# A query transform in plain fp32, taken from the key weights as they land

### What is the reference?

```python
def diff_attention(h, w_in, w_out, ...):
    u = h @ w_in
    q, k, v, gate = jnp.split(u, [2 * H * dk, 4 * H * dk, 4 * H * dk + DA_WIDTH], axis=-1)
    ...
        s = jnp.einsum('bhmqd,bhmkd->bhmqk', qb, k)      # m: the two maps
        s = s - slopes * dist ; causal mask
        p = jax.nn.softmax(s, axis=-1)
        attn = p[:, :, 0] - lam * p[:, :, 1]
        return jnp.einsum('bhqk,bhkd->bhqd', attn, v)
    ...
    o = rmsnorm(o, subln_g) * (1.0 - lam_init)
    return (o * jax.nn.silu(gate)) @ w_out
# around it:  h = rmsnorm(x, norm_g) * (1 + scale) + shift ;  x = x + gate * y ;  rmsnorm(x, final_g)
```

### What was edited?

The query transposes are copied from PSUM as plain float32 by ScalarE and VectorE, two banks each, and are no longer split. A head's product with the key weights is one plain fp32 matmul of 128 columns, in place of a 256-column and a 128-column fp32r matmul. The key weights are read as they land, from four buffers rather than two, and their splits on ScalarE and on VectorE or GpSimd are gone. A piece takes one PSUM bank rather than two, and VectorE makes its low part in one subtraction rather than in two instructions; from the second unit on the pieces alternate between banks 0 and 1, so that a piece waits only for the one two before it.

```diff
+WK_SLOTS = 4
-UNIT_WORK = (("s", 0), ("g", 0), ("q", 0), ("s", 1), ("s", 2), ("q", 1), ("g", 1), ("s", 3), ("w", 0), ("s", 4), ("q", 2), ("g", 2),
-             ("h", 0), ("s", 5), ("s", 6), ("l", 0), ("q", 3), ("g", 3), ("s", 7), ("w", 1))
+UNIT_WORK = (("s", 0), ("g", 0), ("q", 0), ("s", 1), ("s", 2), ("q", 1), ("g", 1), ("s", 3), ("s", 4), ("q", 2), ("g", 2),
+             ("h", 0), ("s", 5), ("s", 6), ("l", 0), ("q", 3), ("g", 3), ("s", 7))
...
-    wk_raw = [at(f"wk_raw{i}", 20 + 4 * i, [P, H, P]) for i in range(2)]
-    wk = [[at(f"wk_{v}{i}", 28 + 8 * i + 4 * j, [P, H, P], F32R) for j, v in enumerate(("hi", "lo"))] for i in range(2)]
-    qT = at("qT_hi_lo", 44, [P, 2 * H, 2, P], F32R)
-    qt_rest = [at(f"q_tilde_rest{i}", 198 + 2 * i, [P, H // 2, P]) for i in range(2)]
+    wk = [at(f"wk{i}", 20 + 4 * i, [P, H, P]) for i in range(WK_SLOTS)]
+    qT = at("qT", 44, [P, 2 * H, P])
...
     def qt_bank(n):
-        return 2 * (n % 2) if n < 4 else 0
+        return n % 4 if n < 4 else n % 2
...
             def load_wk(n):
-                if n >= 2:
-                    sp.wait_ge(wk_lo_ready, n - 1)
-                sp.dma_start(wk_raw[n % 2][:], w_k[2 * (u // 2) + kk, u % 2]).then_inc(wk_loaded[n % 2], 16)
+                if n >= WK_SLOTS:
+                    sp.wait_ge(qt_ps, 2 * (n - WK_SLOTS + 1))
+                sp.dma_start(wk[n % WK_SLOTS][:], w_k[2 * (u // 2) + kk, u % 2]).then_inc(wk_loaded[n % WK_SLOTS], 16)
...
 @block.scalar
-            def split_wk_hi(n):
-                nc.scalar.activation(wk[n % 2][0][:], wk_raw[n % 2][:], ACT.Copy).then_inc(wk_hi_ready, 1)
...
             take_q(0)
-            split_qT_hi(0)
             take_q(2)
-            split_qT_hi(1)
-            split_wk_hi(1)
-            split_qT_hi(2)
-            split_qT_hi(3)
+            take_qT(0)
+            take_qT(2)
...
 @block.vector
             def take_qt_lo(n):
-                nc.vector.tensor_tensor(rest, qt_ps_view(n, 0), qt_view(n, 0).bitcast(F32), ALU.subtract).then_inc(qt_rest_ready, 1)
-                dve.wait_ge(qt_rest_ready, n + 1)
-                nc.vector.tensor_tensor(qt_view(n, 1), qt_ps_view(n, 1), rest, ALU.add).then_inc(qt_lo_ready, 1)
+                low(qt_view(n, 1), qt_ps_view(n), qt_view(n, 0), qt_lo_ready)
...
-            split_first_wk_lo(0)
             take_q(1)
-            split_qT_lo(0)
             take_q(3)
-            split_qT_lo(1)
-            split_first_wk_lo(1)
-            split_qT_lo(2)
-            split_qT_lo(3)
+            take_qT(1)
+            take_qT(3)
...
 @block.gpsimd
-            def split_wk_lo(n):
-                nc.gpsimd.tensor_tensor(wk[n % 2][1][:], wk_raw[n % 2][:], wk[n % 2][0][:].bitcast(F32), ALU.subtract).then_inc(wk_lo_ready, 1)
...
 @block.tensor
             def q_tilde(n):
-                pe.wait_ge(wk_lo_ready, piece + 1)
+                pe.wait_ge(wk_loaded[piece % WK_SLOTS], 16 * (piece // WK_SLOTS + 1))
                 if n >= 4:
-                    pe.wait_ge(qt_lo_ready, n)
-                elif n >= 2:
-                    pe.wait_ge(qt_lo_ready, n - 1)
+                    pe.wait_ge(qt_lo_ready, max(n - 1, 4))
                 for i in range(H // 2):
...
-                    at0 = qt_bank(n) * BANK + 2 * P * i
-                    to = psB[:, at0:at0 + 2 * P]
-                    nc.tensor.matmul(to, wk[piece % 2][0][:, h, :], qT[:, b, :, :].rearrange("p v q -> p (v q)"), start=True, stop=False)
-                    last = nc.tensor.matmul(to[:, 0:P], wk[piece % 2][1][:, h, :], qT[:, b, 0, :], start=False, stop=True)
+                    at0 = qt_bank(n) * BANK + P * i
+                    last = nc.tensor.matmul(psB[:, at0:at0 + P], wk[piece % WK_SLOTS][:, h, :], qT[:, b, :], start=True, stop=True)
                 last.then_inc(qt_ps, 1)
```

More of the change, by code:

```diff
@@ L229, in build_program @@
     wq_last_loaded = [sem(f"wq_last_loaded{c}") for c in range(CH)]
-    wk_loaded = [sem(f"wk_loaded{i}") for i in range(2)]
+    wk_loaded = [sem(f"wk_loaded{i}") for i in range(WK_SLOTS)]
     wg_loaded = [sem(f"wg_loaded{i}") for i in range(3)]
@@ L246, in build_program @@
     key_ssq_ps, key_ssq_taken, key_ms, key_rstd_ready, diag_ready, rstd_ps, rstd_row_ready = sem("key_ssq_ps"), sem("key_ssq_taken"), sem("key_ms"), sem("key_rstd_ready"), sem("diag_ready"), sem("rstd_ps"), sem("rstd_row_ready")
-    q_by_act, q_by_dve, qT_ps, qT_hi, qT_lo = sem("q_by_act"), sem("q_by_dve"), sem("qT_ps"), sem("qT_hi"), sem("qT_lo")
+    q_by_act, q_by_dve, qT_ps, qT_by_act, qT_by_dve = sem("q_by_act"), sem("q_by_dve"), sem("qT_ps"), sem("qT_by_act"), sem("qT_by_dve")
     q_done = sem("q_done")
-    wk_hi_ready, wk_lo_ready, qt_ps, qt_hi_ready, qt_rest_ready, qt_lo_ready = sem("wk_hi_ready"), sem("wk_lo_ready"), sem("qt_ps"), sem("qt_hi_ready"), sem("qt_rest_ready"), sem("qt_lo_ready")
+    qt_ps, qt_hi_ready, qt_lo_ready = sem("qt_ps"), sem("qt_hi_ready"), sem("qt_lo_ready")
     h_scaled, h_full, h_hi_ready, h_lo_ready = sem("h_scaled"), sem("h_full"), sem("h_hi_ready"), sem("h_lo_ready")
@@ L282, in qt_bank, with qt_ps_view @@
     def qt_bank(n):
-        return 2 * (n % 2) if n < 4 else 0
-    def qt_ps_view(n, part):
-        return bank(psB, qt_bank(n), 2).rearrange("p (h v b q) -> p h v b q", h=H // 2, v=2, b=JB)[:, :, part]
+        return n % 4 if n < 4 else n % 2
+    def qt_ps_view(n):
+        return bank(psB, qt_bank(n)).rearrange("p (h b q) -> p h b q", h=H // 2, b=JB)
     def aT_rows(part, jb, kts):
@@ L316, in in_unit @@
                 yield kind, 2 * (u // 2 + 1) + u % 2
-            elif kind == "w" and u + 2 < UNITS:
-                yield kind, 2 * (u + 2) + i
     with es, nc.Block() as block:
@@ L456, in _ @@
         def _(act):
-            def split_wk_hi(n):
-                act.wait_ge(wk_loaded[n % 2], 16 * (n // 2 + 1))
-                if n >= 2:
-                    act.wait_ge(qt_ps, 2 * (n - 1))
-                nc.scalar.activation(wk[n % 2][0][:], wk_raw[n % 2][:], ACT.Copy).then_inc(wk_hi_ready, 1)
             def take_qt_hi(n):
                 act.wait_ge(qt_ps, n + 1)
-                nc.scalar.activation(qt_view(n, 0), qt_ps_view(n, 0), ACT.Copy).then_inc(qt_hi_ready, 1)
+                nc.scalar.activation(qt_view(n, 0), qt_ps_view(n), ACT.Copy).then_inc(qt_hi_ready, 1)
             def make_h(k):
@@ L593, in _ @@
             split_last_wq_hi(CH - 1)
-            split_wk_hi(0)
             def take_q(c):
@@ L599, in take_q, with take_qT @@
                 nc.scalar.activation(q_n[:, c * BANK:(c + 1) * BANK], bank(psA, c), ACT.Copy, scale=SCALE).then_inc(q_by_act, 1)
-            def split_qT_hi(c):
+            def take_qT(c):
                 act.wait_ge(qT_ps, c + 1)
-                nc.scalar.activation(qT[:, 4 * c:4 * c + 4, 0, :], bank(psB, c).rearrange("p (b q) -> p b q", b=4), ACT.Copy).then_inc(qT_hi, 1)
+                nc.scalar.activation(qT[:, 4 * c:4 * c + 4, :], bank(psB, c).rearrange("p (b q) -> p b q", b=4), ACT.Copy).then_inc(qT_by_act, 1)
             take_q(0)
-            split_qT_hi(0)
             take_q(2)
-            split_qT_hi(1)
-            split_wk_hi(1)
-            split_qT_hi(2)
-            split_qT_hi(3)
+            take_qT(0)
+            take_qT(2)
             take_qt_hi(0)
@@ L617, in _ @@
             take_qt_hi(3)
-            split_wk_hi(2)
             split_wg_hi(0)
             split_wg_hi(1)
-            split_wk_hi(3)
             for u in range(UNITS - 2):
@@ L627, in _ @@
                         take_qt_hi(n)
-                    elif kind == "w":
-                        split_wk_hi(n)
                     elif kind == "h":
@@ L720, in take_qt_lo, with take_qT @@
             def take_qt_lo(n):
-                rest = qt_rest[n % 2][:].rearrange("p h (b q) -> p h b q", b=JB)
                 dve.wait_ge(qt_hi_ready, n + 1)
-                nc.vector.tensor_tensor(rest, qt_ps_view(n, 0), qt_view(n, 0).bitcast(F32), ALU.subtract).then_inc(qt_rest_ready, 1)
-                dve.wait_ge(qt_rest_ready, n + 1)
-                nc.vector.tensor_tensor(qt_view(n, 1), qt_ps_view(n, 1), rest, ALU.add).then_inc(qt_lo_ready, 1)
-            def split_qT_lo(c):
-                dve.wait_ge(qT_hi, c + 1)
-                low(qT[:, 4 * c:4 * c + 4, 1, :], bank(psB, c).rearrange("p (b q) -> p b q", b=4), qT[:, 4 * c:4 * c + 4, 0, :], qT_lo)
+                low(qt_view(n, 1), qt_ps_view(n), qt_view(n, 0), qt_lo_ready)
+            def take_qT(c):
+                dve.wait_ge(qT_ps, c + 1)
+                nc.vector.tensor_copy(qT[:, 4 * c:4 * c + 4, :], bank(psB, c).rearrange("p (b q) -> p b q", b=4)).then_inc(qT_by_dve, 1)
             def split_h_lo(k):
@@ L837, in _ @@
                 split_last_wq_lo(c)
-            def split_first_wk_lo(n):
-                dve.wait_ge(wk_hi_ready, n + 1)
-                low(wk[n][1][:], wk_raw[n][:], wk[n][0][:], wk_lo_ready)
             def take_q(c):
@@ L973, in scale_h @@
```

(17 more changed lines are left out.)

### What does the profiler show before the change?

The page is one execution under the profiler, slowest core; times in us unless marked ns, Lnnn a source line. Parts: engine busy times, 40 slices in busy tenths (PEclk is TensorE's granted clock), DMA queues, the critical chain, the costliest instruction groups (busy, mean ns, idle before and its releaser), DMA issues.

```text
span 758.9 us, 8896 instructions; the slowest of 8 cores (751.7 to 758.9 us)
## 1 busy us (share of the span) xinstructions
PE 624.8 (82%) x3320; PEld 540.1 (71%) x3320; DVE 582.9 (77%) x656; ACT 363.3 (48%) x440; POOL 229.3 (30%) x110
## 2 busy tenths in 40 slices
PE   4434345556899999999999999998899999998983
PEld 2222234434688998999899989887799999996762
DVE  2586758878888778877887887679699777787864
ACT  3524242233644444444444444465755555548652
POOL 0325240000933443444333334314123322243002
PEclk9966566776899999999999999999999999999996
DMA  8999999999553433444444444461599888847792
GB/s 256 350 341 336 326 342 346 345 316 338 167 160 121 138 114 125 132 137 139 139 133 133 138 139 139 139 206 71 194 311 303 254 295 270 301 158 241 255 345 69
DMA packets 36907, 166.22 MB, mean 219 GB/s; under 512 B 4225, under 2 KB 4481, under 8 KB 24193
## 3 DMA queue, kind: packets, MB, share of 16 engines
q1 hardware_dynamic: 36866, 165.67, 67.5%
HBM read 164.60 MB, written 1.05 MB: 218 GB/s over the span
## 4 chain that ended last, share of the span: by engine, by line
PE 59%; DMA 23%; DVE 11%; ACT 5%; issue 2%; POOL 0%; ACTq 0%; SPq 0%; POOLq 0%; DVEq 0%
PE psA L1087 23%; PE psA L1121 13%; DMA ada<-ada_T 11%; DMA xT<-x_T 7%; PE psB L1230 6%; PE psB L1097 6%; PE psB L1071 5%; DMA wv_raw<-w_vo 3%; PE psB L1072 2%; DVE ada L810 2%; DVE wg_lo L718 2%; PE psA L1250 1%; DMA wg_raw<-w_g 1%; PE psA L1131 1%; DVE wo_lo L718 1%
## 5 line engine op out<-in xcount | busy, mean ns | idle before, releaser
L977 POOL TENSOR_TENSOR wk_lo<-wk_raw,wk_hi 128x1024 fp32r<-128x1024 f32 x30 | 77.1, 2571 | 172.1 <-ACT wk_hi L461 172.1
L810 DVE SCALAR_TENSOR_TENSOR ada<-ada,c_row 128x2048 f32<-128x2048 f32 x32 | 85.5, 2672 | 54.2 <-DMA ada<-ada_T 54.2
L1087 PE MATMUL psA<-hT_hi,q_tilde_hi 128*128 128x512 f32 (+5 forms) x384 | 112.8, 348 | 4.7 <-DVE scores L760 3.8
L1087 PE MATMUL psA<-hT_lo,q_tilde_hi 128*128 128x512 f32 (+5 forms) x384 | 111.0, 343 | 0.0
L1087 PE MATMUL psA<-hT_hi,q_tilde_lo 128*128 128x512 f32 (+5 forms) x384 | 110.9, 343 | 0.0
L1146 PE MATMUL psA<-wq_hi,hq_hi 128*128 128x512 f32 x60 | 29.9, 648 | 89.1 <-DVE wq_lo L718 89.1
L763 DVE TENSOR_TENSOR scores<-psA,scores 128x1024 f32<-128x1024 f32 (+3 forms) x96 | 71.3, 753 | 27.0 <-PE psA L1087 27.0
L465 ACT ACTIVATE q_tilde_hi<-psB 128x512 fp32r<-128x512 f32 x64 | 38.3, 599 | 104.2 <-PE psB L1072 104.1
L1146 PEld LDWEIGHTS psA<-wq_hi,hq_hi 128*128 128x128 f32 x60 | 16.7, 308 | 99.4 <-DVE wq_lo L718 86.7
L1087 PEld LDWEIGHTS psA<-hT_hi,q_tilde_hi 128*128 128x128 f32 x384 | 69.3, 191 | 11.7 <-DVE scores L760 4.1
L1087 PEld LDWEIGHTS psA<-hT_lo,q_tilde_hi 128*128 128x128 f32 x384 | 71.2, 190 | 6.3
(11 more groups left out here) (155 smaller groups left out, 1465.1 us busy)
## 6 DMA issues: line engine op xcount, KB each, us to landing
ada<-ada_T SPq DMA_DIRECT2D x32, 1024.0 KB, 15.6
wv_raw<-w_vo SPq DMA_DIRECT2D x32, 1024.0 KB, 7.1
xT<-x_T SPq DMA_DIRECT2D x32, 512.0 KB, 10.4
wk_raw<-w_k SPq DMA_DIRECT2D x32, 512.0 KB, 4.2
wg_raw<-w_g SPq DMA_DIRECT2D x64, 256.0 KB, 2.7
ada_gate<-ada_T SPq DMA_DIRECT2D x16, 1024.0 KB, 7.3
wq_raw<-w_q SPq DMA_DIRECT2D x15, 1024.0 KB, 19.0
x_cols_raw<-x_cols SPq DMA_DIRECT2D x16, 512.0 KB, 8.1
```

The lines of the kernel that those rows point to most:

```text
L810: nc.vector.scalar_tensor_tensor(out=ada[n % 4][:], in0=ada[n % 4][:], scalar=1.0, in1=c_row[:], op0=ALU.mult, op1=ALU.mult, accum_out=mod ...
L977: nc.gpsimd.tensor_tensor(wk[n % 2][1][:], wk_raw[n % 2][:], wk[n % 2][0][:].bitcast(F32), ALU.subtract).then_inc(wk_lo_ready, 1)
L1087: last = nc.tensor.matmul(psA[:, to:to + c1 - c0], qt[m][a][:, kk, jb * P:(jb + 1) * P], hT[(2 * g + kk) % 4][b][:, c0:c1], start=(kk == 0 ...
```

### How fast was the old version?

| what | value |
|---|---|
| time, median of 3 | 764.85 us (763.99 to 765.83) |
| profiled execution: span of its slowest core, its only time listed | 758.9 us |
| spans of the 8 cores | 751.7 to 758.9 us |
| TensorE busy | 624.8 us (82%) |
| VectorE busy | 582.9 us (77%) |
| ScalarE busy | 363.3 us (48%) |
| GpSimd busy | 229.3 us (30%) |
| chain of waits, shares of the span | TensorE 59%, DMA 23%, VectorE 11%, ScalarE 5% |

### What did the forecast say?

The prediction took TensorE's own instructions to bound the steady stretch. It summed 764.85 - 1.0 (product) - 2.3 (waits at the score stage's start) to about 761.5 us, between 757.0 and 765.5 us.

### What happened to the run time?

Run time went down by 1.8%.

The changed kernel takes 751.91 us, beside 765.76 us for the kernel before (medians of 5): 13.9 us less. The ratio is 0.982, with a 95% interval of 0.980 to 0.984. The forecast was 761.5 us with a range down to 757.0 us, so the gain is about four times the forecast one. In some executions one or both dies ran at a lower granted clock (one of these five took 791 us at 0.82 on one die, against 0.91 on the other); the medians are of all executions, the ratios leave such ones out.

A forecast was written before the change was run, and what follows sets the result against it.

The forecast's parts named there:

- What one head costs TensorE: Key-weight product of one head on TensorE: 0.24 us before, about 0.225 us after, counted as -1.0 us in all.
- The forecast price of the new product, 0.225 us: One head's plain fp32 product on TensorE: a quarter of the columns of a 0.9 us product, so about 0.225 us.
- the estimated 3.8 us: Difference between old and new product on TensorE over 256 heads, estimated from the profile rows.
- The cut from 3.8 to 1.0 us: Product on TensorE: a short pass hides its weight load less well, so only -1.0 us of 3.8 us was taken.
- The strongest fear: 128-column passes on TensorE each 0.04 us longer: 20 us over 256 heads, about 782 us; chance of slower 0.10.
- 0.45 us a pass of the forecast: Plain fp32 on TensorE: eight 512-column records take 3.60 us for four products, 0.45 us a pass, 0.9 us a product.
- The step that failed first: Steady stretch, 240 to 300 us: TensorE bounds the kernel, so work taken from the other engines is worth almost nothing.
- The step that failed second: Score stage start: of 5.8 us of TensorE waits 3.5 us is given back, as GpSimd's hT chain stays; -2.3 us.
- 2.3 us were forecast: Gain counted at the start of the score stage: 5.8 us of TensorE waits less 3.5 us given back.

### Why the forecast gain was too small

The gain of 13.9 us came mainly from two things that the forecast priced too low: a wait of TensorE in every unit, which its busy time hid (about 6 us), and VectorE instructions held up by GpSimd's splits of key weights in the first two units (5.6 us, of which a part was given back).

**What one head costs TensorE came out near the forecast, in part by luck.** The forecast took 1.0 us off for replacing a 256-column and a 128-column fp32r matmul by one plain fp32 matmul of 128 columns. The kernel before with this product alone took 765.06 us beside 766.48 us (ratio 0.998, 0.996 to 1.000), 1.5 us less, and a unit of the score stage was 0.10 us shorter. The forecast price of the new product, 0.225 us, came out: it took 0.22 us. The old one was taken as 0.24 us from a single step; over whole pieces it is 0.23 us, so the estimated 3.8 us should have been about 2 us. The cut from 3.8 to 1.0 us, on the ground that a short pass hides its weight load less well, had no row behind it, and it made up for the misreading. The strongest fear, that each pass would take 0.04 us longer, did not come true: the passes started 0.11 us apart, a quarter of the 0.43 us between passes with 512 columns. (The 0.45 us a pass of the forecast divides 3.60 us by eight, which counts the last record's overhang; the starts are 0.43 us apart.)

**The step that failed first: that work taken from VectorE, ScalarE and GpSimd in the steady stretch is worth almost nothing, as TensorE is busy for 59.53 of 60 us there.** In that stretch the same one of the four pieces was late in every unit. This is the kernel before, TensorE's timeline on core 5 (start us, duration us):

```profile
313.11 0.57 PE L1087 MATMUL psA<-hT_lo,q_tilde_hi 128*128 128x448 f32 x2
313.52 0.57 PE L1087 MATMUL psA<-hT_hi,q_tilde_lo 128*128 128x448 f32 x2
314.22 0.35 PE L1071 MATMUL psB<-qT_hi_lo,wk_hi 128*128 128x256 f32 x1
```

One pair of score matmuls follows the other after 0.41 us, but the piece starts 0.70 us after the last pair, 0.29 us late. The record of that pair ends at 314.09 us, so only 0.13 us of the delay shows as idle time, and the list of waits had no more than 0.6 us for the whole of 240 to 480 us. The starts must be compared, not the busy time. VectorE and GpSimd at that place say why:

```profile
310.82 1.93 DVE L718 TENSOR_TENSOR wg_lo<-wg_raw,wg_hi 128x512 fp32r<-128x512 f32 x1 [0.18 <-ACT wg_hi L484]
312.67 0.68 DVE L724 TENSOR_TENSOR q_tilde_rest<-psB,q_tilde_hi 128x512 f32<-128x512 f32 x1
313.39 0.69 DVE L726 TENSOR_TENSOR q_tilde_lo<-psB,q_tilde_rest 128x512 fp32r<-128x512 f32 x1
```

```profile
307.04 2.81 POOL L977 TENSOR_TENSOR wk_lo<-wk_raw,wk_hi 128x1024 fp32r<-128x1024 f32 x1 [6.45 <-ACT wk_hi L461]
309.81 2.39 POOL L973 TENSOR_TENSOR xT<-xT,rstd_row 128x1024 f32<-128x1024 f32 x1
```

GpSimd's split of key weights pushes its next multiplication to 309.81 to 312.20 us. VectorE's split of gate weights, 0.69 us elsewhere, reads two operands in SBUF and ends only after that: 1.93 us. Then come two low instructions for the piece, 0.68 and 0.69 us, and only then may the next piece start, since it waits for the piece just before it. The Trainium skill, page "SBUF — State Buffer", section "SBUF: two separate sides", says that VectorE with two SBUF inputs and GpSimd take a shared pair of ports in turn, each for a whole instruction. The trace agrees: GpSimd's multiplication ends at 312.20 us and the split 0.55 us later.

The changed kernel breaks this chain in three places: no split on GpSimd, one low instruction, a piece that waits for the one two before it. With the old wait for the piece just before put back alone (752.0 us), most units take 19.19 us; with the splits of key weights and the old wait back (752.01 us), all do, so the one low instruction is enough by itself. With the second low instruction back as well (758.31 us) a unit takes 19.57 us, against 19.66 us before. This last step cost 0.8% of the time (ratio 0.994 against 0.986 to the kernel before), about 6 us. Whether either of the other two would be enough without the one low instruction no run shows. **So some 6 us of the 13.9 us are a wait of 0.3 to 0.4 us in every unit, which TensorE's busy time hid.** The place is seen in the traces: within a unit, TensorE's instructions start at the same times in the kernel with the second low instruction and in the one without it, up to this piece. It comes 0.28 us later with that instruction, and everything behind its first record 0.36 us later.

Why one instruction of 0.7 us tips it is seen in the kernel with the splits and the old wait back but one low instruction. VectorE, GpSimd and TensorE, core 5:

```profile
307.76 1.48 DVE L717 TENSOR_TENSOR wg_lo<-wg_raw,wg_hi 128x512 fp32r<-128x512 f32 x1 [0.18 <-ACT wg_hi L487]
309.17 0.68 DVE L717 TENSOR_TENSOR q_tilde_lo<-psB,q_tilde_hi 128x512 fp32r<-128x512 f32 x1
```

```profile
303.97 2.40 POOL L991 TENSOR_TENSOR wk_split_lo<-wk,wk_split_hi 128x1024 fp32r<-128x1024 f32 x1 [6.41 <-ACT wk_split_hi L464]
306.32 2.37 POOL L961 TENSOR_TENSOR xT<-xT,rstd_row 128x1024 f32<-128x1024 f32 x1
```

```profile
310.87 0.38 PE L1055 MATMUL psB<-qT,wk 128*128 128x128 f32 x2
```

The low part ends at 309.85 us, 1.02 us before its piece starts. In the kernel before, a piece starts 0.14 us after the end of the low part that it waits for, so 0.88 us are to spare here. The second low instruction adds 0.72 us. It adds 0.45 us more through GpSimd, for it also moves an earlier gate split of VectorE's so far back that GpSimd's split begins beside it. That gate split in the kernel before:

```profile
306.90 0.68 DVE L718 TENSOR_TENSOR wg_lo<-wg_raw,wg_hi 128x512 fp32r<-128x512 f32 x1
```

GpSimd's split, which began at 307.04 us, then takes 2.81 us in place of 2.40 us, and the next gate split 1.93 us in place of 1.48 us. Together, 1.17 us overrun the 0.88 us by 0.29 us; 0.28 us were measured.

**The step that failed second: of 5.8 us of waits at the start of the score stage "I give back 3.5 us", as the first scores still need GpSimd's chain.** It is true that the first scores come no sooner: TensorE now waits 3.6 us for GpSimd's hT, and they start 10.3 us after the last query product (median of the cores), against 10.1 us. But the first two units then take 4.5 and 1.9 us less, 6.4 us where 2.3 us were forecast. Before, VectorE was blocked there by GpSimd's first splits, on the path. Kernel before, core 5:

```profile
202.98 5.48 DVE L718 TENSOR_TENSOR wg_lo<-wg_raw,wg_hi 128x512 fp32r<-128x512 f32 x2
...
210.15 2.61 DVE L718 TENSOR_TENSOR wg_lo<-wg_raw,wg_hi 128x512 fp32r<-128x512 f32 x1
...
228.22 1.35 DVE L868 SCALAR_TENSOR_TENSOR neg_lam<-lam_exp 128x1 f32<-128x1 f32 x1 [0.32 <-ACT lam_exp L636]
229.61 0.15 DVE L870 TENSOR_SCALAR one_less_lam<-neg_lam 128x1 f32<-128x1 f32 x1
229.80 2.12 DVE L873 TENSOR_SCALAR shift_lam<-shift_cols,one_less_lam 128x16 f32<-128x16 f32 x1
```

```profile
202.72 5.20 POOL L977 TENSOR_TENSOR wk_lo<-wk_raw,wk_hi 128x1024 fp32r<-128x1024 f32 x2
...
209.85 2.36 POOL L973 TENSOR_TENSOR xT<-xT,rstd_row 128x1024 f32<-128x1024 f32 x1 [1.12 <-DMA xT<-x_T]
...
226.75 2.81 POOL L977 TENSOR_TENSOR wk_lo<-wk_raw,wk_hi 128x1024 fp32r<-128x1024 f32 x1 [6.40 <-ACT wk_hi L461]
229.52 2.36 POOL L973 TENSOR_TENSOR xT<-xT,rstd_row 128x1024 f32<-128x1024 f32 x1
```

The same instructions in the kernel after, core 5:

```profile
207.37 0.81 DVE L701 TENSOR_TENSOR wg_lo<-wg_raw,wg_hi 128x512 fp32r<-128x512 f32 x1 [0.19 <-ACT wg_hi L475]
...
224.66 0.14 DVE L840 SCALAR_TENSOR_TENSOR neg_lam<-lam_exp 128x1 f32<-128x1 f32 x1
...
225.03 0.23 DVE L845 TENSOR_SCALAR shift_lam<-shift_cols,one_less_lam 128x16 f32<-128x16 f32 x1
```

An instruction on one column falls from 1.35 to 0.14 us, and its work did not change. With the splits put back alone and read by nobody (757.29 us), units 1 and 2 took 25.4 and 20.7 us again (25.6 and 21.3 us before, 21.1 and 19.4 us after). That settles that the splits cost these 5 to 6 us. ScalarE's half of the splits came back with GpSimd's, so it is the rows above that name GpSimd: VectorE's long instructions end where GpSimd's end (229.57 beside 229.56 us, 231.92 beside 231.88 us).

**Something was given back, which the forecast didn't see either.** The first two units lose 5.6 us with the splits back, but the whole kernel only 0.5% (ratio 0.987 against 0.982, about 4 us), as its steady units take 19.19 us, and those of the changed kernel 19.42 us (medians of the cores). In some units of the changed kernel GpSimd's multiplication now meets VectorE's low part of hT. The changed kernel, VectorE, GpSimd and TensorE on core 5:

```profile
317.47 3.32 DVE L701 TENSOR_TENSOR hT_lo<-xT,hT_hi 128x1024 fp32r<-128x1024 f32 x1
```

```profile
317.31 2.40 POOL L945 TENSOR_TENSOR xT<-xT,rstd_row 128x1024 f32<-128x1024 f32 x1 [17.62 <-DMA xT<-x_T]
```

```profile
321.45 0.74 PE L1046 MATMUL psA<-hT_hi,q_tilde_hi 128*128 128x512 f32 x2 [0.42 <-DVE q_tilde_lo L701]
```

The low part takes 3.32 us, not 1.22 us, and TensorE waits. Without the splits GpSimd starts this multiplication when its input lands by DMA, anywhere from 0.1 to 19.4 us into a unit, and 33 of the 88 low parts in units 3 to 13 of the eight cores were held up (over 1.5 us). On the three cores with none of them every unit took 19.19 us; on the core with all eleven the mean was 19.67 us. It differs from one execution to the next: with the old wait put back, also without splits, 8 of 88 were held up. In the kernels with the splits the multiplication follows right behind a split, 2.9 to 3.4 us into each of these units, and no low part was held up.

**The sum.** 1.5 us are the product, about 6 us the wait in each unit, and 2.5 to 4 us the splits' blocking of VectorE net of what was given back (ratio 0.986 to 0.987 with the splits back, against 0.982 to 0.983). These shares hold for changes put back in this order; the second low instruction put back alone cost nothing that shows. That is about 11 us of 13.9 us. The rest, some 3 us, lies between the kernel before with the plain product alone (ratio 0.998) and the changed kernel with splits, wait and second instruction back (0.994). These two differ in the query's split, the first two splits of key weights and the layout in PSUM. In their traces the first two units, the later ones and the end of the score stage agree within 0.1 us, so the rest is not in the score stage. The time from the last query product to the first score is 10.8 us in one and 9.4 us in the other, but 10.1 us in the trace of the kernel before, so it may be 0.7 us or 1.4 us of that rest. No run took these parts one by one, the two kernels were timed in different sets of runs, and the intervals (0.002 to 0.003 to either side) are as wide as what is left; it stays open.

### What carries over to other kernels?

Before you call an engine's time its own, compare the starts of its instructions with those of the same sequence where nothing precedes it: a busy share of 99% hid a wait worth about 6 us here. When an instruction on VectorE takes several times as long as its twins, look at what GpSimd does at that moment; work taken off GpSimd can be worth more than its own time, and it can also move the next GpSimd instruction to a worse place. A wait that stands on several delays can go away with one of them, so put them back together, not only one at a time, before you say what removed it.

### What did the runs show of the hardware?

- VectorE's instructions with two operands in SBUF and GpSimd's ones excluded each other for whole instructions: a split of 0.69 us took up to 2.6 us, and instructions of 0.14 and 0.23 us took 1.35 and 2.12 us (the second reads one tensor and one column of scalars), each beside a GpSimd instruction of 2.4 to 2.8 us. An addition of 1024 columns with one operand in PSUM took 1.23 us with GpSimd busy all that time (kernel before, 309.42 us), and 1.21 to 1.23 us elsewhere, so it was not held up; nor was an instruction from one column in SBUF to another (0.15 us at 229.61 us, GpSimd busy).
- A plain fp32 matmul is two records on TensorE. At a granted clock of 1.00, with 128 columns each record takes 0.11 us, so the product (0.22 us) costs no more than fp32r matmuls of 256 and 128 columns (0.23 us). With 512 columns the eight records start 0.43 us apart (kernel before, from 689.98 us), about twice the 0.23 us of an fp32r matmul of 512 columns. The Trainium skill, page "FP8 and Floating Point Precision", section "TensorE Precision Notes", names four passes for true fp32; two records at twice the time each, as at 512 columns, agree with it.
- A matmul's record on TensorE reaches past the start of the next one: eight records that started 0.11 us apart lasted 0.27 us each. So a piece that started 0.29 us late showed only 0.13 us of idle time.
